# Layer 0 of a hybrid attention block: projection and attention as one written-out pipeline of 56 steps

## The chip, the cores and the metric

The kernel runs on one core of a Trainium2 chip. The metric is the device time of one execution in microseconds (us), the median of several. The core has TensorE (PE, matrix products and transposes, with its weight loads shown as PEld), VectorE (DVE), ScalarE (ACT), GpSimd (POOL) and SyncE (SP, which here issues most transfers), each with its own instruction order, tied together by semaphores that the kernel sets and waits for by hand. Matmul results land in PSUM, here one tile PB of eight banks with 512 float32 columns each; everything else lives in SBUF.

## The reference

Two transformer layers on 512 latent and 256 context tokens, width 1024, all in float32. Layer 0 (the part that is changed) projects the modulated tokens and runs two kinds of attention over all 768 tokens, or for context queries over the 256 context tokens:

```python
aq, ak, av, bq, bk, bv = jnp.split(h @ w_in, splits, axis=-1)
bq = rms_norm(bq.reshape(b, s, B_HEADS, HEAD_DIM), qk_g[0])      # 8 query heads of 64
bk = rms_norm(bk.reshape(b, s, B_KV_HEADS, HEAD_DIM), qk_g[1])   # 2 key/value heads
# rotary embedding of the latent tokens' aq, ak, bq, bk; then
# differential attention, 4 heads with two maps each (values 128 wide):
p = softmax_f32(s)
a = (p[:, :, 0] - lam * p[:, :, 1]).astype(v.dtype)
o = rms_norm(jnp.einsum('bhqk,bkhe->bqhe', a, v), sub_g) * (1.0 - lam_init)
# grouped-query attention, 8 heads, 4 to a key/value head:
s = jnp.einsum('bqgrd,bkgd->bgrqk', q, k) * (HEAD_DIM ** -0.5)
p = softmax_f32(s).astype(v.dtype)
```

Around it stand the modulation (`s_c @ w_mod[l] + b_mod[l]`, 24 chunks of 512 columns for both layers), the output projection with layer norm and router (stage C), a mixture of 32 experts with the two best per token, and layer 1, which has neighbourhood attention in place of the two kinds above.

## The kernel before, in words

Tokens are cut into NT = 6 tiles of 128: tiles 0 and 1 are context, 2 to 5 latent. HT holds the transposed modulated tokens, eight blocks of 128 features. A projection of a tile is eight accumulating matmuls (each is two instructions in float32), HT's block standing still and the weights WC passing.

Layer 0 runs as four phases, one after the other. Phase PA (`a0`) loops over the four differential heads, two to a pass of the loop on TensorE. For a head, `project_rows` (L516) projects q and k of six tiles (256 columns, L522); ACT copies them out, DVE rotates them (`rope`, L1473), TensorE transposes them back (L531), ACT writes them to QT and KTr. The values of the head are projected in two lots of three tiles (L538), the second one behind the first scores. Then `attention` (L555) walks six units (tiles 2, 0, 3, 4, 5, 1): scores of the two maps (L580) into banks 0 to 3, maxima on DVE (L1521), exp on ACT (L1069), weighing of the two maps on DVE (L1532 to L1534), transposes of the weights (L598) into banks 4 and 5, copies to PT by ACT and DVE, values (L614) into bank 6 or 7, output by DVE (L1558). After that come phase KV (keys and values of the grouped-query heads, 256 columns), phase QP (all eight query heads, 512 columns, into QQ), and phase PBB (`b0`): a loop of four passes over pairs of heads, twelve units each, one head per unit; the transposes of a unit are issued before the values of the unit ahead of it.

Of the 24 modulation chunks, 20 are computed beside this (`late_mod`, L484): SP loads a chunk of w_mod (2 MB) into the single buffer LATE when the chunk before it is used (semaphore `late_used`, L355), TensorE multiplies it (64 instructions, L475), DVE adds it to MODR (L1424). PA takes four chunks per head, KV and QP two each. SP's order also holds the weights of the next head (L424), and POOL copies a table of 3.7 MB once the first six projections are through (L1283).

## Time and profile before

| what | us |
|---|---|
| median of 3 runs (2394.35 to 2398.01) | 2394.6 |
| profiled execution, its own time | 2412.16 |
| its span, first to last instruction | 2410.4 |
| layer 0, phase PA with the first tile's start (52.5 to 359.2) | 306.7 |
| layer 0, phases KV and QP (359.2 to 452.0) | 92.8 |
| layer 0, phase PBB (452.0 to 607.7) | 155.7 |
| TensorE busy over the span | 1991.1 (83%) |
| DVE, ACT, POOL busy over the span | 649.0, 467.8, 316.7 |

All durations below come from the profiled execution. A row of a timeline begins with the start, in microseconds from the span's start, and the time that the row's instructions took together; in square brackets stands how long the engine was idle before and which engine, tile and line released it. TensorE's matmuls overlap at their ends, so the distance of two starts is a little less than the time in the row. The granted clock is given as a share of full speed.

### The profile page before, as it was taken

How to read it: one execution, taken by the hardware profiler on the slowest of the kernel's cores; microseconds unless marked ns; L12 is line 12 of the kernel's file. 1: busy time of each engine (PE TensorE's matmuls, PEld its weight loads, DVE VectorE, ACT ScalarE, POOL GpSimd, SP SyncE). 2: the span in 40 equal slices, each digit the busy share in tenths (PEclk: the TensorE clock that was granted, in tenths of full speed). 3: DMA queues.
4: the chain of work that ended last, by engine and by line, in shares of the span. 5: the costliest groups of instructions: out<-in, count | busy, mean ns of one | idle time of the engine just before them, and what ended most of it. 6: DMA issues, size and time to landing. Idle time of an engine off the chain costs nothing.

```text
span 2410.4 us, 36386 instructions
## 1 busy us (share of the span) xinstructions
PE 1991.1 (83%) x13861; PEld 1138.6 (47%) x13861; DVE 649.0 (27%) x1569; ACT 467.8 (19%) x1097; POOL 316.7 (13%) x445
## 2 busy tenths in 40 slices
PE   4787888778984998999994699999984999999991
PEld 3676765456443333333331476776643333333330
DVE  2144443444565000000003521131274000000005
ACT  1122221334000111111112432232200111111111
POOL 0000002300001221221211210001001222221211
PEclk8898999899995999999997799999985999999995
DMA  9643344400304899999995111131413999999993
GB/s 286 213 132 112 120 135 134 144 0 0 122 27 162 342 419 419 420 421 417 414 418 185 56 43 30 30 107 30 174 38 148 389 420 419 419 415 413 412 373 107
DMA packets 155690, 546.29 MB, mean 227 GB/s; under 512 B 26097, under 2 KB 65065, under 8 KB 137825
## 3 DMA queue, kind: packets, MB, share of 16 engines
q1 hardware_dynamic: 135392, 494.29, 52.6%
q0 software_dynamic: 14352, 26.89, 3.3%
q10 hardware_dynamic: 5872, 24.07, 2.8%
q8 instruction: 54, 0.88, 0.2%
q14 instruction: 20, 0.16, 0.0%
HBM read 537.99 MB, written 32.49 MB: 237 GB/s over the span
## 4 chain that ended last, share of the span: by engine, by line
PE 55%; DMA 29%; DVE 7%; issue 4%; ACT 3%; SPq 1%; POOL 1%; ACTq 0%; POOLq 0%; DVEq 0%; PEld 0%; PEldq 0%
DMA BIG<-in_w 21%; PE PB L773 13%; PE PB L711 6%; DMA ROWS<-in_w_mod 4%; PE PB L614 4%; PE PB L580 4%; PE PB L672 4%; PE PB L522 3%; PE PB L796 3%; PE PB L598 3%; PE PB L661 2%; PE PB L664 2%; PE PB L781 2%; PE PB L475 2%; ACT BIG L1069 2%
## 5 line engine op out<-in xcount | busy, mean ns | idle before, releaser
L773 PE MATMUL PB<-BIG,HT 128*64 128x512 f32 x2048 | 458.6, 601 | 42.4 <-DMA BIG<-in_w 42.4
L773 PEld LDWEIGHTS PB<-BIG,HT 128*64 128x64 f32 x2048 | 143.4, 138 | 316.6 <-issue 265.6
L796 PE MATMUL PB<-BIG,HT 128*64 128x512 f32 x1024 | 233.9, 598 | 27.2 <-DVE HT L1765 25.9
L1759 DVE TENSOR_TENSOR HT<-HT,PB 128x256 f32<-128x256 f32 x64 | 27.0, 422 | 522.2 <-ACT HT L1135 522.2
L522 PE MATMUL PB<-BIG,HT 128*128 128x256 f32 (+1 forms) x576 | 157.1, 428 | 9.3 <-issue 5.8
L614 PE MATMUL PB<-BIG 128*128 128x128 f32 x1184 | 158.2, 280 | 4.7 <-ACT BIG L1079 4.7
L614 PEld LDWEIGHTS PB<-BIG 128*128 128x128 f32 x1184 | 144.2, 194 | 13.2 <-ACT BIG L1079 7.8
L796 PEld LDWEIGHTS PB<-BIG,HT 128*64 128x64 f32 x1024 | 73.9, 136 | 151.5 <-issue 147.6
L711 PE MATMUL PB<-BIG,HT 128*128 128x512 f32 x320 | 141.2, 600 | 0.0
L580 PE MATMUL PB<-BIG 64*128 64x128 f32 (+2 forms) x704 | 103.7, 423 | 38.1 <-ACT BIG L1069 26.3
L522 PEld LDWEIGHTS PB<-BIG,HT 128*128 128x128 f32 x576 | 110.3, 197 | 44.6 <-issue 32.1
L781 PE MATMUL PB<-BIG,HT 128*32 128x256 f32 x2176 | 124.5, 381 | 0.0
L598 PE MATMUL PB<-CO,BIG 128*128 128x128 f32 x592 | 93.2, 285 | 27.8 <-ACT BIG L1069 17.3
L1135 ACT ACTIVATE HT<-PB 128x256 f32<-128x256 f32 x64 | 24.6, 384 | 459.2 <-PE PB L773 459.2
L1516 DVE CUSTOM_DVE_ANT_0 BIG<-PB,BIG 128x512 f32<-128x512 f32 x64 | 44.3, 692 | 247.8 <-PE PB L580 246.6
L1324 POOL DMA_INDIRECT HT<-h_rows,IX x98 | 102.0, 1041 | 66.7 <-POOL IX L1321 52.1
L1333 POOL DMA_INDIRECT expert_rows<-OO,IY x98 | 97.9, 999 | 64.2 <-POOL IY L1330 52.5
L1330 POOL COPY IY<-IDX 128x2 int32 (+1 forms) x64 | 11.5, 179 | 664.4 <-ACT OO L1144 664.4
L1144 ACT ACTIVATE OO<-PB 128x512 f32<-128x512 f32 x64 | 38.2, 598 | 303.7 <-PE PB L800 202.4
L711 PEld LDWEIGHTS PB<-BIG,HT 128*128 128x128 f32 x320 | 61.2, 194 | 73.0 <-issue 73.0
L1079 ACT ACTIVATE BIG<-PB 128x512 f32<-128x512 f32 (+1 forms) x136 | 73.0, 537 | 102.1 <-PE PB L598 101.5
L598 PEld LDWEIGHTS PB<-CO,BIG 128*128 128x128 f32 x592 | 66.9, 144 | 53.0 <-ACT BIG L1064 20.9
(226 smaller groups left out, 2256.9 us busy)
## 6 DMA issues: line engine op xcount, KB each, us to landing
BIG<-in_w SPq DMA_DIRECT2D x192, 2048.0 KB, 19.0
ROWS<-in_w_mod SPq DMA_DIRECT2D x20, 2048.0 KB, 8.5
BIG<-in_w_in_odd SPq DMA_DIRECT2D x24, 512.0 KB, 6.2
OO<-expert_rows ACTq DMA_DIRECT2D x10, 1024.0 KB, 5.2
BIG<-in_w_mod SPq DMA_DIRECT2D x4, 2048.0 KB, 18.7
BIG<-in_w_in_even SPq DMA_DIRECT2D x12, 512.0 KB, 6.5
ROWS<-mod_rows SPq DMA_DIRECT2D x12, 512.0 KB, 7.4
h_rows<-OO ACTq DMA_DIRECT2D x10, 512.0 KB, 2.6
```

Source lines behind the costliest of these rows:

```text
L522: last = mm(PB[:, 6 + t % 2, 0:width], HT[:, k, P * t:P * (t + 1)], w[:, k, 0:width], start=k == 0, stop=k == KT - 1)
L580: last = mm(PB[:, banks[h] + b, at:at + n], (q if q is not None else QT)[half, n0:n0 + P], keys[half, first:first + n], start=True, stop=True)
L598: last = tr(PB[:, b, P * c:P * (c + 1)], src[:, P * j:P * (j + 1)], ident)
L614: last = mm(PB[:, 6 + u % 2, 0:P], PT[:, u % 2, j, :], v[:, kt_, :], start=j == 0, stop=j == len(js) - 1)
L672: last = mm(PB[:, bank, P * c:P * (c + 1)], HT[:, k, P * t:P * (t + 1)], w[:, k, 2 * P:3 * P], start=k == 0, stop=k == KT - 1)
L711: last = mm(PB[:, 2 * (n % 2) + h, 0:512], HT[:, k, P * t:P * (t + 1)], WO[h][:, k, :], start=k == 0, stop=k == KT - 1)
L773: last = mm(PB[CA * h:CA * (h + 1), 2 * u, :], XTA[u][:, at:at + CA], W13[u][:, :, k, 256 * h:256 * (h + 1)], start=k == 0, stop=k == KT - 1)
L781: last = mm(PB[CB * q:CB * (q + 1), 2 * u + 1, 0:256], XTB[u][:, at:at + CB], W13[u][:, :, k, P * q:P * (q + 1)], start=k == 0, stop=k == ...
L796: last = mm(PB[CA * h:CA * (h + 1), 6, :], HTA[u][:, at:at + CA], W2[u][:, f, 512 * h:512 * (h + 1)], start=f == 0, stop=f == 3)
L1079: fn(PT[:, u % 2, 0:n0, :], PB[:, 4 + (u % 2 if ph.local else 0), 0:P * n0].rearrange("p (j n) -> p j n", j=n0), ACT.Copy).then_inc(ph.s(" ...
L1324: po.indirect_dma_start(dst, None, h2_d[l].rearrange("t (a d) -> (t a) d", a=pieces), bass.IndirectOffsetOnAxis(ap=IX[:, u, a:a + 1], axis=0),
L1333: po.indirect_dma_start(y_d[l].rearrange("t (a d) -> (t a) d", a=pieces), bass.IndirectOffsetOnAxis(ap=IY[:, u, a:a + 1], axis=0), src, No ...
```

## The change

The four phases become one written-out sequence, without loops, on each engine (`even`, on PE, ACT and DVE). There are eight stages: four differential heads, then four pairs of grouped-query heads, one head of each key/value group in a pair. Step g (0 to 55) projects one tile (tile g mod 6 of stage g div 6), transposes back what was projected two steps before, and does attention of unit n = g - 8 with the scores of unit n + 1. A projection is 384 columns wide (q, k and values together) in the differential stages and in the first pair's stage, where the columns of k and values are those of the grouped-query heads; 128 (the two query heads) in the last three. A step with a paired unit does its two heads one after the other, with half of the projection between the parts of each.

Chunk n of the modulation goes behind projection n + 2, into spare columns of the same bank, and its load waits for the semaphore of the projection (`pj`) instead of `late_used`. Projections and their transposes share banks 6 and 7, the transposes of the weights use banks 4 and 5 in halves, and outputs stand in the last quarter of bank 4; so `trans` waits for the output before it (`att_o_out`). Weights are loaded by `stage_weights`. The norms of the differential heads (`squares` on ACT, `norm_heads` on POOL) move beside the first paired units. Layer 1 uses a copy of `attention` with the same instructions.

```diff
+        EVEN_T = [2, 0, 3, 4, 5, 1]
+        NHA, NPB = 4, 4
+        NSTAGE = NHA + NPB
+        NPROJ, NUNIT, NUA = NSTAGE * NT, NSTAGE * NT, NHA * NT
+        LAG = NT + 2
+        MOD_AT = 2
+        LAST_T = NUA + 2 * (NUNIT - NUA)
...
+            def stage_weights(st):
+                if st >= 2:
+                    sp.wait_ge(S("pj"), NT * (st - 1))
+                if st < NHA:
+                    parts = [(P * a, P, 512 * a + P * st) for a in range(3)]
+                else:
+                    parts = [(HD * h, HD, 1536 + 256 * h + HD * (st - NHA)) for h in range(2)]
+                if st == NHA:
+                    parts.append((P, 2 * P, 2048))
+                for dst, n, start in parts:
+                    sp.dma_start(WC[st % 2][:, :, dst:dst + n], we[:, :, start:start + n]).then_inc(S(f"we_loaded{st % 2}"), 16)
+            sp.wait_ge(S("first_used"), FIRST)
+            stage_weights(0)
+            stage_weights(1)
+            late(0, 5)
+            stage_weights(2)
+            late(5, 11)
+            stage_weights(3)
+            late(11, 17)
+            stage_weights(4)
...
+                def project(g, ks):
+                    st, t = divmod(g, NT)
+                    width = 3 * P if st <= NHA else P
+                    w = WC[st % 2]
+                    if ks[0] == 0:
+                        if t == 0:
+                            pe.wait_ge(S(f"we_loaded{st % 2}"), 48 * (st // 2 + 1) if st <= NHA else (48 * 2 + 32 if st == 5 else 48 * 3 + 32 if st == 6 else 48 * 2 + 64))
+                        if g >= 2:
+                            pe.wait_ge(S("qk_out"), g - 1)
+                    for k in ks:
+                        last = mm(PB[:, 6 + g % 2, 0:width], HT[:, k, P * t:P * (t + 1)], w[:, k, 0:width], start=k == 0, stop=k == KT - 1)
+                    if ks[-1] == KT - 1:
+                        if mod_at(g) is not None:
+                            pe.wait_ge(S("late_loaded"), (mod_at(g) + 1) * 16)
+                            last = mod_rows(6 + g % 2, 3 * P, LATE)
+                        last.then_inc(S("pj"), 1)
...
+                def trans(n, m):
+                    st, t = unit(n)
+                    c = part(n, m)
+                    if n < NUA:
+                        pe.wait_ge(S("a0_probs"), n + 1)
+                    else:
+                        pe.wait_ge(S("att_exp"), 2 * n + m + 1)
+                    if c:
+                        pe.wait_ge(S("att_o_out"), c)
...
+                def values(n, m):
+                    st, t = unit(n)
+                    c = part(n, m)
+                    pe.wait_ge(S("att_pt_a"), c + 1)
+                    pe.wait_ge(S("att_pt_d"), c + 1)
+                    nj = n_keys(t) // P
+                    for j in range(nj):
+                        last = mm(PB[:, 4, 3 * P:4 * P], PTE[:, c % 2, j, :], values_of(st)[:, j, :], start=j == 0, stop=j == nj - 1)
+                    last.then_inc(S("att_o"), 1)
...
+                for g in range(NPROJ + LAG):
+                    n = g - LAG
+                    if 2 <= g < NPROJ + 2:
+                        rotated_T(g - 2)
+                    if n >= 0:
+                        trans(n, 0)
+                    if 0 <= n + 1 < NUNIT:
+                        scores(n + 1)
+                    if n >= 0:
+                        values(n, 0)
+                    if g < NPROJ:
+                        project(g, range(4 if n >= NUA else KT))
+                    if g == NPROJ + 2:
+                        pe.wait_ge(S("qk_out"), NPROJ)
+                        pe.wait_ge(S("mod_added"), 12 + FIRST)
+                        mod_columns(1, 6)
+                    if n >= NUA:
+                        trans(n, 1)
+                        if g < NPROJ:
+                            project(g, range(4, KT))
+                        values(n, 1)
+                pe.wait_ge(S("att_o_out"), LAST_T)
...
-            w_free(PA)
             stage_a(0)
-            loop(PA, rows_iter(PA, 256, 2, 3, KTr, V))
-            pe.wait_ge(S("kv_loaded"), 16)
-            pe.wait_ge(S("mod_added"), 12 + FIRST)
-            mod_columns(1, 2)
-            project_rows(KV, 0, WC[0], 256, 1, [16, 17])
-            pe.wait_ge(S("kv_qk_out"), 6)
-            pe.wait_ge(S("wq_loaded"), 16 * 8)
-            project_rows(QP, 0, WQ, 512, 4, [18, 19])
-            QP.wait(pe, "qk_out", NT)
-            pe.nop(nofuse=True).then_inc(S("wo_free"), 1)
-            with pe.Fori(0, PBB.iters) as i:
-                pe.wait_ge(S("q_copied"), i + 1)
-                attention(PBB, i, BK, BV, QC)
+            even()
...
+                for g in range(NPROJ + LAG):
+                    n = g - LAG
+                    if 1 <= g <= NPROJ:
+                        take(g - 1)
+                    if 2 <= g < NPROJ + 2:
+                        give(g - 2)
+                    if n >= 0:
+                        transposed(n, 0)
+                    if 0 <= n + 1 < NUNIT:
+                        exps(n + 1, 0)
+                        exps(n + 1, 1)
+                    if n >= NUA:
+                        transposed(n, 1)
+                    if NUA <= n - 1 < NUA + NT:
+                        squares(n - 1 - NUA)
...
+            for g in range(NUA, NPROJ):
+                root("rms", g - NUA + 1, 0, 4 if g // NT == NHA else 2, MS)
+                if NUA <= g - LAG < NUA + NT:
+                    norm_heads(g - LAG - NUA)
...
+                for g in range(NPROJ + LAG):
+                    n = g - LAG
+                    if n - 1 >= NUA:
+                        outs(n - 1, 1)
+                    if 1 <= g <= NPROJ and n >= NUA:
+                        turn(g - 1)
+                    if n >= 0:
+                        transposed(n, 0)
+                    if 0 <= n + 1 < NUNIT:
+                        maxima(n + 1, 0)
+                        maxima(n + 1, 1)
+                    if n >= 0:
+                        outs(n, 0)
+                    if 1 <= g <= NPROJ:
+                        if n < NUA:
+                            turn(g - 1)
+                        turned(g - 1)
+                    if g == NPROJ + 2:
+                        next_columns()
+                    if 0 <= n + 1 < NUA:
+                        weigh(n + 1)
+                    if n >= NUA:
+                        transposed(n, 1)
+                outs(NUNIT - 1, 1)
```

On TensorE, in grouped-query attention before: scores of two heads (L580), then transposes (L598) of one unit ahead of the values (L614) of the last.

```order
L580 MATMUL PB<-BIG 128x512 [waits att_exp]
L580 MATMUL PB<-BIG 128x512
L580 MATMUL PB<-BIG 128x256 x2
L301 REGISTER_ALU [waits att_exp]
L598 MATMUL PB<-CO,BIG 128x128 [waits att_pt_d,att_pt_a]
L598 MATMUL PB<-CO,BIG 128x128 x5
L614 MATMUL PB<-BIG 128x128 [waits att_pt_d,att_pt_a]
L614 MATMUL PB<-BIG 128x128 x5
```

No projection stands among these rows, and the transposes wait for `att_exp` and for the copies of the transposes before (`att_pt_d`, `att_pt_a`).

The same place now: L539 transposes of the rotated tile, L569 transposes of the weights, L554 scores, L579 values, L529 the projection.

```order
L569 MATMUL PB<-CO,BIG 128x128 [waits att_o_out,att_exp]
L569 MATMUL PB<-CO,BIG 128x128 x5
L554 MATMUL PB<-BIG 128x512 [waits att_exp]
L554 MATMUL PB<-BIG 128x512
L554 MATMUL PB<-BIG 128x256 x2
L579 MATMUL PB<-BIG 128x128 [waits att_pt_d,att_pt_a]
L579 MATMUL PB<-BIG 128x128 x5
L529 MATMUL PB<-BIG,HT 128x128 [waits qk_out]
L529 MATMUL PB<-BIG,HT 128x128 x3
L569 MATMUL PB<-CO,BIG 128x128 [waits att_o_out,att_exp]
L569 MATMUL PB<-CO,BIG 128x128 x5
L529 MATMUL PB<-BIG,HT 128x128 x4
```

The scores of the next unit and the two halves of a projection stand between transposes and values, and each lot of transposes waits for `att_o_out`.

On TensorE, a projection with its chunk in a differential head before (L522 projection, L475 chunk, L531 transposes):

```order
L522 MATMUL PB<-BIG,HT 128x256 [waits a0_pj_out]
L522 MATMUL PB<-BIG,HT 128x256 x7
L486 ISA
L487 REGISTER_ALU [waits late_loaded]
L475 MATMUL PB<-ROWS 32x128 [waits mod_added]
L475 MATMUL PB<-ROWS 32x128 x31
L301 REGISTER_ALU
L531 MATMUL PB<-CO,BIG 128x128 [waits a0_rope]
L531 MATMUL PB<-CO,BIG 128x128
L522 MATMUL PB<-BIG,HT 128x256 [waits a0_pj_out]
L522 MATMUL PB<-BIG,HT 128x256 x7
```

Now, step 9 and the start of step 10 (L481 is the chunk):

```order
L554 MATMUL PB<-BIG 128x256 x2
L579 MATMUL PB<-BIG 128x128 [waits att_pt_d,att_pt_a]
L579 MATMUL PB<-BIG 128x128
L529 MATMUL PB<-BIG,HT 128x384 [waits qk_out]
L529 MATMUL PB<-BIG,HT 128x384 x7
L481 MATMUL PB<-ROWS 32x128 [waits late_loaded]
L481 MATMUL PB<-ROWS 32x128 x31
L539 MATMUL PB<-CO,BIG 128x128 [waits rope]
L539 MATMUL PB<-CO,BIG 128x128
L569 MATMUL PB<-CO,BIG 128x128 [waits att_o_out,a0_probs]
L569 MATMUL PB<-CO,BIG 128x128 x5
```

Attention (L569, L554, L579) stands between two projections, which are 384 wide, and the chunk comes after each projection of steps 2 to 21.

On DVE, a stretch of grouped-query attention before: L1558 the output, L1521 the maxima of the next unit, L1545 the copy of the transposes, L1555 the reciprocal of the sum.

```order
L1558 TENSOR_SCALAR OO<-PB,RCP 128x64
L301 REGISTER_ALU [waits att_max]
L1521 TENSOR_REDUCE NMX<-PB 128x1 [waits att_scores]
L301 REGISTER_ALU
L1545 COPY BIG<-PB 128x256 [waits att_o,att_probs_T]
L1555 RECIPROCAL RCP<-SUM 128x1 [waits att_exp,att_o_out]
L61 REGISTER_ALU
```

The rotation is not among them; it has gone ahead with the projections.

On DVE, a step of the paired heads now: L1527 and L1529 the output of the head before, L1463 to L1474 the rotation of the tile projected last, L1514 the copy of the transposes, L1495 the maxima of the next unit.

```order
L1527 RECIPROCAL RCP<-SUM 128x1 [waits att_o_out,att_exp]
L1529 TENSOR_SCALAR OO<-PB,RCP 128x64 [waits att_o,dve_steps]
L1463 TENSOR_TENSOR BIG<-BIG 128x128 [waits pj_out,rope]
L1464 TENSOR_REDUCE MS<-BIG 128x2 [waits dve_steps]
L1465 TENSOR_SCALAR MS<-MS 128x2 [waits dve_steps]
L1469 TENSOR_TENSOR BIG<-BIG 128x128
L1474 TENSOR_TENSOR BIG<-BIG 128x4x16 x2
L1514 COPY BIG<-PB 128x384 [waits att_probs_T]
L1495 TENSOR_REDUCE NMX<-PB 128x1 [waits att_scores,att_max] x2
L1527 RECIPROCAL RCP<-SUM 128x1 [waits att_o_out,att_exp]
L1529 TENSOR_SCALAR OO<-PB,RCP 128x64 [waits att_o,dve_steps]
L1485 TENSOR_TENSOR BIG<-BIG 128x128 [waits qk_T,dve_steps]
```

The first head's output (the second L1529) stands behind the two maxima, and the copy behind the rotation.

## Rows read from the trace of the kernel before

**Rows 1.** The windows by stage: length, busy us (instructions) per engine, granted clock, DMA.
```profile
452.00:607.70 155.70, 123.73 (x832) 94.80 (x833) 68.22 (x192) 63.71 (x149) 1.12 (x1) 0.92 0.08 27
...
52.50:607.70 555.20, 451.08 (x3651) 347.92 (x3651) 226.27 (x590) 153.60 (x431) 41.01 (x39) 0.94 0.35 112
```

**Rows 2.** The chain in order of time: start, us, what; modulation chunks.
```profile
66.34 8.52 DMA ROWS<-in_w_mod
...
86.96 20.35 DMA ROWS<-in_w_mod
...
305.28 9.20 DMA ROWS<-in_w_mod
```

**Rows 3.** TensorE's timeline, its waits: start, us, line, operation, idle before, releaser.
```profile
142.32 3.69 PE L522 MATMUL PB<-BIG,HT 128*128 128x256 f32 x16 [0.65 <-DVE OO L1558]
...
218.33 6.65 PE L522 MATMUL PB<-BIG,HT 128*128 128x256 f32 x16 [5.76 <-issue]
...
460.80 2.93 PE L580 MATMUL PB<-BIG 64*128 64x512 f32 x8 [1.57 <-ACT BIG L1069]
...
607.72 1.07 PE L692 MATMUL PB<-CO,OO 128*128 128x128 f32 x8 [1.02 <-DVE OO L1558]
```

**Rows 4.** TensorE's timeline in the first differential head.
```profile
54.45 3.72 PE L522 MATMUL PB<-BIG,HT 128*128 128x256 f32 x16 [1.89 <-ACT HT L973]
...
62.65 3.64 PE L475 MATMUL PB<-ROWS 128*32 128x128 f32 x64 [4.49 <-DMA ROWS<-in_w_mod]
...
74.99 1.95 PE L475 MATMUL PB<-ROWS 128*32 128x128 f32 x64 [0.86 <-DMA ROWS<-in_w_mod]
...
77.15 3.62 PE L522 MATMUL PB<-BIG,HT 128*128 128x256 f32 x16
...
80.60 0.38 PE L531 MATMUL PB<-CO,BIG 128*128 128x128 f32 x2
...
80.82 3.62 PE L522 MATMUL PB<-BIG,HT 128*128 128x256 f32 x16
```

**Rows 5.** TensorE's timeline in the 512-wide query projection.
```profile
422.39 7.03 PE L522 MATMUL PB<-BIG,HT 128*128 128x512 f32 x16
...
429.26 0.60 PE L531 MATMUL PB<-CO,BIG 128*128 128x128 f32 x4
```

**Rows 6.** TensorE's timeline in grouped-query attention, two latent heads and context.
```profile
476.30 1.56 PE L580 MATMUL PB<-BIG 64*128 64x512 f32 x8 [0.23 <-ACT BIG L1069]
...
477.79 0.87 PE L598 MATMUL PB<-CO,BIG 128*128 128x128 f32 x6
...
478.50 1.50 PE L614 MATMUL PB<-BIG 128*128 128x128 f32 x12
...
482.83 0.70 PE L580 MATMUL PB<-BIG 64*128 64x256 f32 x4 [0.23 <-ACT BIG L1069]
...
485.91 1.50 PE L614 MATMUL PB<-BIG 128*128 128x128 f32 x12
...
487.35 0.70 PE L580 MATMUL PB<-BIG 64*128 64x256 f32 x4
```

**Rows 7.** Groups by line and shape, 452 to 607 us: busy, mean ns, idle.
```profile
L1521 DVE TENSOR_REDUCE NMX<-PB 128x1 f32<-128x768 f32 x32 | 30.2, 953 | 39.1 <-PE PB L580 39.1
```

**Rows 8.** DVE's timeline: weighing, a rotation with norm, multiplications.
```profile
196.14 1.02 DVE L1534 SCALAR_TENSOR_TENSOR BIG<-BIG,RCP 128x768 f32<-128x768 f32 x1
...
363.83 0.29 DVE L1483 TENSOR_TENSOR BIG<-BIG 128x128 f32<-128x128 f32 x1 [2.71 <-ACT BIG L1019]
...
365.17 0.29 DVE L1497 TENSOR_TENSOR BIG<-BIG 128x128 f32<-128x128 f32 x1
...
413.52 0.69 DVE L1483 TENSOR_TENSOR BIG<-BIG 128x512 f32<-128x512 f32 x1 [4.25 <-ACT BIG L1019]
...
420.82 1.13 DVE L1483 TENSOR_TENSOR BIG<-BIG 128x512 f32<-128x512 f32 x1 [2.78 <-ACT BIG L1019]
```

**Rows 9.** POOL's timeline beside the last DVE row.
```profile
420.11 1.29 POOL L1304 TENSOR_TENSOR OO<-OO,SUBG 128x512 f32<-128x512 f32 x1
```

More of the change, by code:

```diff
@@ L296, in s @@
             def s(self, what):
-                return S(f"att_{what}" if what in UNIT_STEPS else f"{self.family}_{what}")
+                return S(f"att_{what}" if what in UNIT_STEPS else f"{self.name}_{what}")
             def wait(self, eng, what, n):
-                eng.wait_ge(self.s(what), n + (self.before[what] if what in UNIT_STEPS else self.first))
-            def after(self, other):
-                for w in UNIT_STEPS:
-                    self.before[w] = other.before[w] + other.iters * other.nu * (other.maps if w in PER_MAP else 1)
-                return self
@@ L326, in build @@
-        PBB = Phase("b0", 4, [(t, s) for t in [2, 3, 4, 5, 0, 1] for s in range(2)], 1, False).after(PA)
-        KV, QP = Phase("kv", 1, [], 1, False), Phase("q0", 1, [], 1, False)
-        PN = Phase("n1", 8, [(t, s) for t in range(NCT, NT) for s in range(2)], 1, True).after(PBB)
+                eng.wait_ge(self.s(what), n + (self.before[what] if what in UNIT_STEPS else 0))
+            def jt(self, t):
+                return [2, 5, 0, 1] if t == NCT else [t - 1, t, 0, 1]
+        PN = Phase("n1", 8, [(t, s) for t in range(NCT, NT) for s in range(2)])
@@ L556, in scores, with attention @@
+            def attention(ph, i, keys, v):
                 def scores(u):
                     t = ph.units[u][0]
-                    n0 = P * (t - (NCT if ph.local else 0))
-                    if ph.maps == 2:
-                        banks = [ph.region(u, 0), ph.region(u, 1)]
-                        if u >= 1:
-                            ph.wait(pe, "exp", (ph.nu * i + u) * 2)
-                    else:
-                        banks = [ph.region(u, 0), ph.region(u + 1, 0)]
-                        if ph.local and u >= 4:
-                            ph.wait(pe, "max", ph.nu * i + u - 2)
-                        if not ph.local and u >= 2:
-                            ph.wait(pe, "exp", ph.nu * i + u)
@@ L578, in scores @@
+                    if u >= 4:
+                        ph.wait(pe, "max", ph.nu * i + u - 2)
+                    a, b = (P * j for j in ph.jt(t)[0:2])
+                    pieces = [(0, a, P), (P, b, P), (256, 0, CTX)]
+                    for at, first, n in pieces:
                         for h in range(2):
                             half = slice(HD * h, HD * (h + 1))
-                            last = mm(PB[:, banks[h] + b, at:at + n], (q if q is not None else QT)[half, n0:n0 + P],
-                                      keys[half, first:first + n], start=True, stop=True)
@@ L582, in scores @@
-                            if (b, at, first, n) == pieces[-1]:
+                            last = mm(PB[:, banks[h], at:at + n], QT[half, n0:n0 + P], keys[half, first:first + n], start=True, stop=True)
+                            if (at, first, n) == pieces[-1]:
                                 last.then_inc(ph.s("scores"), 1)
@@ L1220, in half @@
                     body(i)
[L1222 to L1241 removed]
+            even()
             stage_c(0)
@@ L1289, in root @@
                 tt(src[:, lo:hi], src[:, lo:hi], MHALF[:, 0:hi - lo], ALU.pow).then_inc(S(f"{what}_root"), 1)
-            def roots(what, count):
-                with po.Fori(0, count) as n:
-                    root(what, n + 1, 0, 2, MS)
             def norm_heads(t):
```

528 lines of the change are left out of this document (209 added, 319 removed).

## Prediction

> **What bounds the kernel now.** I read the chain that ended last first: TensorE ends most of it, DMA the next part, and the expert weights, which the change leaves alone, are most of the DMA part. So only the stretch that is rewritten counts: layer 0 from the first projection to the last attention output. The windows by stage give it 555.2 us, with TensorE busy for 451.1 of them at a mean granted clock of 0.94, DVE for 226.3 and ACT for 153.6; its last part, grouped-query attention, has 155.7 [rows 1]. The reader is to see some 104 us in which TensorE does nothing and nobody else is the bound either.
>
> The chain in order of time and TensorE's timeline tell where these holes are. A modulation chunk (2 MB, one buffer) is asked for when the chunk before it is used up; the chain has 8.52 us for the first such load and 9.20 for the last of the eight that have no heavier traffic beside them (their mean is 8.38), and 20.35 for the one that meets POOL's table copy [rows 2]. At a head's start in grouped-query attention TensorE waits 1.57 us for an exp with nothing to do beside it, and where the body of two heads repeats, 5.76 us are put to "issue" [rows 3]. The arithmetic stays; what can be won is holes.
>
> **Prices on TensorE.** Matmuls are pipelined, so I take start to start. Projecting a 256-wide tile: 77.15 to 80.60, 3.45; its two transposes 0.22; a modulation chunk 1.95 [rows 4]. 512 wide: 422.39 to 429.26, 6.87 [rows 5]. The new 384-wide projection stands in no row; its bounds are these two, and I take the middle, 5.16 (an estimate). Attention of a latent tile (768 keys): scores of two heads or maps 1.49, six transposes 0.71, values 1.44 [rows 6]. A context tile (256 keys): scores 0.64 (0.70 less the 0.06 that start to start takes off), and by the third of the matmuls 0.27 and 0.48. The 128-wide projection has 16 instructions like the twelve of the values: 1.92 (estimate).
>
> **The change part by part**, by the 56 steps g; the unit in attention is n = g - 8. A step is named by the tiles of n and of n + 1, whose scores stand in it.
>
> Steps 0 to 7, filling. The start stays at 54.45 [rows 4]: same work ahead, same first weights. Two projections to 64.8; step 2 (0.22 + 5.16 + 1.95) to 72.1. From here a step is its load: 8.38, 0.18 of hand-over, and 1.95, so 10.51; steps 3 to 5 end at 103.6. Now three transfers start at once, as one count releases them: chunk 4, the stage-2 weights, POOL's table. I take the 20.35 of the load that met the table, with 0.18 and 1.95: step 6 ends at 126.1. Step 7 is 10.51 and 2 more for the weights that stand before its chunk: 138.6. Bounds of these two steps: 21 us with no contention; 46 if the table's 12 delays one chunk and the weights (1.5 MB, so three quarters of 8.38: 6.3) delay both.
>
> Steps 8 to 21 carry one chunk each. TensorE needs 0.22 + 0.71 + 1.49 + 1.44 + 5.16 + 1.95 = 10.97 in a latent-to-latent step, 10.1 (to context) and 9.6 (from context) in the others, where the load decides with 10.51. Four at 10.97 and ten at 10.51 are 149; two more sets of weights in the queue at 2 us each: 153, to 291.6. DVE fits: two maxima of 0.953 [rows 7], an output, a rotation of 1.3 and a weighing (1.02 and two small operations [rows 8]) are over some 7.7 us into the step; their transposes come in the next.
>
> Steps 22 to 31, no chunks. Eight with a wide projection: 4 x 9.02 + 2 x 8.16 + 2 x 7.62 = 67.6. In six the rotation has two tables and a norm, some 3 us of DVE where the small one has 2 [rows 8]; in two short steps the weighing is then 0.9 late: 1.8. In step 30, which projects 128 columns, DVE's sequence decides (7.3), in step 31 TensorE (4.4). Sum 81.1, to 372.7.
>
> Steps 32 to 47, two single heads after each other with half a projection between. Here the change adds a wait: the transposes of a head wait for the output of the head before, as outputs now share a bank with them; before, a head's transposes ran ahead of the last head's values. Queued behind that wait on TensorE are scores, values and projection; DVE and ACT wait for these. From the end of values by way of DVE to the next matmul a row has 0.65 [rows 3]: a hole in every step. Then 0.71 + 1.49 + 1.44 reach 4.3 and half a projection 5.3; the second transposes need the first head's output, which stands on DVE behind the two maxima (2.95 to 4.85), so 5.45: a hole of 0.2. With 0.71 + 0.96 + 1.44 the step is 8.55. In the same way to context 8.0, from context 6.7. Sixteen steps: 2 x 46.5 + 31.8 = 124.8, to 497.5. The rotation before the copy on DVE (1.34 us to its sum [rows 8]) is hidden by the transposes and scores; without that cover a step grows by at most this.
>
> Steps 48 to 55 project nothing. Latent to latent stays near 8.25 with about 2 us of holes, the others are 6.85 and 6.4, the last 4.5: together 54.4, to 551.9. Two latent heads take 6.53 today (476.30 to 482.83 [rows 6]): here the new order is slower by 1.7 a step.
>
> On SP the output weights and the rows of the next stage move behind the last projection. They have the 54 us of those eight steps; the nearest rows are loads of 8 to 20 us. I cost them nothing. The instructions of layer 1 and of the experts stay.
>
> The stretch ended at 607.72 [rows 3]; less 551.9 that is 55.8. One allowance, for the low clock: the last steps have the idle share of today's grouped-query attention, whose clock is 0.92 [rows 1], so 8% of 54.4; and in the filling a chunk after a wait may take 3.64 for 1.95, as at 62.65 [rows 4]. Together 6: a gain of 50. The profiled execution is 2412.16 us, 1.76 around its span of 2410.4, and becomes 2362; the median of the runs, 17.6 below it, becomes 2345.
>
> One row speaks against the change: a multiplication on DVE took 1.13 us at 420.82 and 0.69 at 413.52 [rows 8], while POOL multiplied a tile (1.29 us [rows 9]). In steps 33 to 38 POOL now does its norm beside the rotations; at 0.44 for each I take 2.6 us, hidden in the rotation's slack. The Trainium skill (SBUF — State Buffer, "Who interferes with whom") has it that such a DVE operation and a POOL operation take turns on one port pair and the loser is blocked for the whole instruction; the row agrees in kind, and the worst case by that rule is rival 3.
>
> **Rivals.**
> 1. Nothing overlaps in the paired steps: scores 1.49, two heads of transposes, copy, values and output (0.71 + 0.6 + 1.44 + 0.65 = 3.4 each) and 1.92 of projection, 10.2 for 8.55. Sixteen latent steps, and eight of context tiles at 1 us, cost 34: gain 16, 2379. For it: the new wait. Against: scores and half projections stand in just these gaps.
> 2. Weights delay the chunks: three stage loads by 6.3 each where I took 2, and 5 more by the table's longer bound: 18, gain 32, 2363. For it: the 20.35 [rows 2]. Against: a chunk is asked for ahead of the weights.
> 3. POOL blocks DVE for two of its multiplications in each of six steps: 6 x 2 x 1.29, 15 us less some slack, gain 36, 2359. The page of the Trainium skill named above is what speaks for it; against it, one row of six shows a loss, of 0.44.
> 4. Slower: the holes in each of the 24 paired steps bring TensorE to its low clock there. Their work, about 140 us at 2.4 GHz, takes twice as long at 1.2; if half of it is hit, 70 more: 2415. It decides from 36% of it on. For it: scores of 2.93 at 460.80 after a wait of 1.57 [rows 3]. Against: 1.49 at 476.30 after a wait of 0.23 [rows 6], and the forecast's holes are 0.2 to 1 us.
> 5. The pipeline does not hold: a hand-over more than priced, 1 us, in each of the 48 steps with attention, and the time is the old one. Against: the rows have 0.2 to 0.65 for whole hand-overs.
>
> **How the numbers follow.** Forecast 0.58, rivals 0.14, 0.12, 0.05, 0.07, 0.04. The forecast's own spread: contention 13 down and 20 up, the wide projection 10 either way (it hides behind chunks in 20 of 30), clock 6: 2325 to 2368. The range takes in rivals 2 and 3 and reaches rival 1: 2322 to 2378. Below 0.2% (4.8 us) a change can't be told from none here. Faster 0.89 (forecast, rivals 1 to 3), same 0.03, slower 0.08 (rival 4 and the worse part of 5).
>
> **What would show it.** Right: projections of 16 instructions in about 5.2 us; steps 8 to 21 of 10.5 to 11 us with the chunk as their last wait; paired latent steps of 8.5; no "issue" wait; the last output near 552. Wrong: chunk loads well above 9 us after step 8; transposes that wait over 1 us for outputs; scores near 2.9 us; a next stage that waits for its rows.

## The result, and the profile after

The changed kernel takes 2378.57 us (median of 4 runs, 2375.39 to 2381.25), the kernel before in the same series 2394.47 (2393.40 to 2398.01): a ratio of 0.9923, interval 0.9896 to 0.9949, a gain of 15.9 us by the medians and of 18 by the ratio. In a later series it gains 20.6 (e9). The forecast was 2345, with a range of 2322 to 2378 and a gain of 50. Faster was right; the size was wrong by a factor of three, and the time lies just above the range. Two executions of the series below, one of e6 (2780.89 us) and one of the kernel before (5320.86 us), ran in a slower state and are left out of every median and count.

The two traces that stand side by side do not show 15.9 us. The traced execution went from 2412.16 to 2378.01 us, by 34.2. So there are two questions: why the traced gain is 34 and not 50, and why the runs gained only half of what the traces show.

For the first, the windows of the changed kernel by the stages of the forecast (length, busy us of the engines, granted clock, share of the DMA queues, GB/s); before had one stretch of 553.3 us from the first projection to the last output.

```profile
56.42:145.50 89.08, 64.62 (x533) 39.50 (x533) 14.60 (x44) 7.88 (x30) 1.87 (x3) 0.87 0.65 207
145.50:296.60 151.10, 145.27 (x1436) 96.79 (x1432) 66.24 (x168) 39.74 (x126) 0.00 (x0) 1.00 0.65 217
296.60:380.80 84.20, 78.62 (x397) 51.67 (x393) 55.18 (x155) 29.09 (x90) 6.81 (x7) 1.00 0.07 14
380.80:507.90 127.10, 109.82 (x837) 91.31 (x837) 81.76 (x255) 53.93 (x176) 32.01 (x40) 1.00 0.02 6
507.90:570.95 63.05, 45.33 (x269) 33.27 (x267) 25.30 (x78) 17.57 (x46) 0.69 (x1) 0.87 0.39 136
sum 514.53, PE 443.66 PEld 312.53 DVE 243.06 ACT 148.22 POOL 41.39; mean PE 88.73 PEld 62.51 DVE 48.61 ACT 29.64 POOL 8.28
```

Step by step, in us:

| steps | forecast | trace after |
|---|---|---|
| 0 to 7, filling | 84.2 | 89.1 |
| 8 to 21, with chunks | 153.0 | 151.1 |
| 22 to 31 | 81.1 | 84.2 |
| 32 to 47, pairs with projections | 124.8 | 127.1 |
| 48 to 55, pairs alone | 54.4 | 63.1 |
| sum (forecast: and 6 for the clock) | 503.5 | 514.5 |

The middle held within some 3 us in each part. The two ends did not, and they are the two stretches whose granted clock is 0.87 instead of 1.00. TensorE's timeline shows the prices: the wide projection takes 5.26 from start to start (170.72 to 175.98; forecast 5.16), and a paired latent step 8.50 (491.60 to 500.10; forecast 8.55). The hole in front, forecast at 0.65, is 0.43 us; there the transposes (L569) wait for DVE's output (L1529).

```profile
170.72 5.33 PE L529 MATMUL PB<-BIG,HT 128*128 128x384 f32 x16
175.98 1.95 PE L481 MATMUL PB<-ROWS 128*32 128x128 f32 x64
```

```profile
491.60 0.85 PE L569 MATMUL PB<-CO,BIG 128*128 128x128 f32 x6 [0.43 <-DVE OO L1529]
492.38 1.56 PE L554 MATMUL PB<-BIG 64*128 64x512 f32 x8
493.87 1.60 PE L579 MATMUL PB<-BIG 128*128 128x128 f32 x12
495.31 1.06 PE L529 MATMUL PB<-BIG,HT 128*128 128x128 f32 x8
...
497.98 1.58 PE L579 MATMUL PB<-BIG 128*128 128x128 f32 x12
...
500.10 0.85 PE L569 MATMUL PB<-CO,BIG 128*128 128x128 f32 x6 [0.43 <-DVE OO L1529]
```

The next stage, the output projection of layer 0, begins at 570.95 us where before began at 607.72 [rows 3]. It takes 132.7 us from there to the first matmul of the routing (703.67), and before took 131.0. Its first transposes take 1.94 us and its first wide projection 15.4 us (575.56 to 590.96), because the clock is still low: windows of these two stretches have a granted clock of 0.50 and 0.89, and 1.00 from the second projection on.

### The profile page after: what moved, and what is told of

It reads as the page before. It is cut to its first block, busy times and chain, and to the rows that moved or that the text cites. A ratio compares the mean times of both kernels' runs of the same rounds, so it can differ in the third digit from the quotient of the medians.

```text
span 2376.2 us, 35462 instructions
## 1 busy us (share of the span) xinstructions
PE 1986.7 (84%) x13669; PEld 1104.0 (46%) x13669; DVE 667.5 (28%) x1683; ACT 464.0 (20%) x1139; POOL 317.0 (13%) x457
## 4 chain that ended last, share of the span: by engine, by line
PE 55%; DMA 31%; DVE 9%; issue 3%; ACT 1%; SPq 1%; POOL 1%; DVEq 0%; ACTq 0%; POOLq 0%
DMA BIG<-in_w 23%; PE PB L780 12%; PE PB L718 6%; DMA ROWS<-in_w_mod 5%; PE PB L529 4%; PE PB L679 4%; PE PB L579 3%; PE PB L803 3%; PE PB L668 3%; PE PB L640 2%; PE PB L671 2%; PE PB L788 2%; PE PB L481 2%; PE PB L554 2%; PE PB L569 2%
## 5 line engine op out<-in xcount | busy, mean ns | idle before, releaser
L529 PE MATMUL PB<-BIG,HT 128*128 128x384 f32 (+1 forms) x768 | 201.6, 413 | 5.0 <-ACT BIG L1022 3.3
L529 PEld LDWEIGHTS PB<-BIG,HT 128*128 128x128 f32 x768 | 125.5, 193 | 64.7 <-issue 4.8
L1567 DVE CUSTOM_DVE_ANT_0 BIG<-PB,BIG 128x512 f32<-128x512 f32 x64 | 44.3, 692 | 248.3 <-PE PB L618 247.0
L579 PE MATMUL PB<-BIG 128*128 128x128 f32 x672 | 95.3, 289 | 13.8 <-DVE BIG L1514 12.8
L579 PEld LDWEIGHTS PB<-BIG 128*128 128x128 f32 x672 | 83.0, 196 | 32.7 <-issue 17.0
L718 PEld LDWEIGHTS PB<-BIG,HT 128*128 128x128 f32 x320 | 61.2, 194 | 73.7 <-issue 73.7
L788 PEld LDWEIGHTS PB<-BIG,HT 128*32 128x32 f32 x2176 | 67.2, 110 | 47.9 <-issue 7.0
L1030 ACT ACTIVATE BIG<-PB,NMX 128x768 f32<-128x768 f32 (+1 forms) x96 | 72.0, 754 | 86.1 <-DVE NMX L1495 86.1
L1495 DVE TENSOR_REDUCE NMX<-PB 128x1 f32<-128x768 f32 (+1 forms) x96 | 70.4, 774 | 60.0 <-PE PB L554 58.7
L679 PEld LDWEIGHTS PB<-BIG,HT 128*128 128x128 f32 x768 | 87.0, 192 | 0.4
```

Of the source, the lines that this page charges most:

```text
L529: last = mm(PB[:, 6 + g % 2, 0:width], HT[:, k, P * t:P * (t + 1)], w[:, k, 0:width], start=k == 0, stop=k == KT - 1)
L579: last = mm(PB[:, 4, 3 * P:4 * P], PTE[:, c % 2, j, :], values_of(st)[:, j, :], start=j == 0, stop=j == nj - 1)
L679: last = mm(PB[:, bank, P * c:P * (c + 1)], HT[:, k, P * t:P * (t + 1)], w[:, k, 2 * P:3 * P], start=k == 0, stop=k == KT - 1)
L718: last = mm(PB[:, 2 * (n % 2) + h, 0:512], HT[:, k, P * t:P * (t + 1)], WO[h][:, k, :], start=k == 0, stop=k == KT - 1)
L788: last = mm(PB[CB * q:CB * (q + 1), 2 * u + 1, 0:256], XTB[u][:, at:at + CB], W13[u][:, :, k, P * q:P * (q + 1)], start=k == 0, stop=k == ...
L1030: fn(PR[:, n % 2, m, 0:n_keys(t)], PF[:, 1024 * m:1024 * m + n_keys(t)], ACT.Exp, bias=NMX[:, n % 4, m:m + 1], accum_out=SUM[:, n % 4, m:m ...
```

## The experiments

All times are medians of the runs of one series, and each ratio is to the kernel before, run beside it on the same chip. The chips differ by some us: where kernels of two series are compared by their medians, the difference of the ratios stands beside it.

| kernel | median us | ratio | interval |
|---|---|---|---|
| changed kernel | 2378.6 | 0.9923 | 0.9896 to 0.9949 |
| e1 before again | 2398.0 | 1.0008 | 0.9986 to 1.0029 |
| e2 table copy late | 2365.2 | 0.9863 | 0.9836 to 0.9889 |
| e3 banks for paired outputs | 2358.6 | 0.9833 | 0.9807 to 0.9860 |
| e4 norms late | 2372.4 | 0.9894 | 0.9867 to 0.9921 |
| e5 before, table copy late | 2395.4 | 1.0000 | 0.9985 to 1.0015 |
| e6 the three edits | 2334.3 | 0.9751 | 0.9722 to 0.9780 |
| e7 and dense last steps | 2327.1 | 0.9719 | 0.9693 to 0.9744 |
| e8 banks, last steps only | 2364.7 | 0.9870 | 0.9836 to 0.9904 |
| e9 changed kernel again | 2379.8 | 0.9911 | 0.9888 to 0.9935 |
| e10 as e8, again | 2370.7 | 0.9880 | 0.9856 to 0.9904 |

**The kernel before, a second time (e1).** No edit.

> The kernel before, unchanged, traced a second time. Theory A (the 17.6 us by which the first traced execution of before lay above its median sat in layer 0 and should not have been carried into the forecast): the trace has a span of 2393 to 2397 us, and layer 0, from the first projection to the last attention output, takes about 538 us where the first trace has 553; what follows it keeps its 1803 us within 4 us. Theory B (the 17.6 us sat in a later stage): layer 0 takes 553 us again and what follows is some 17 us shorter. Theory C (a traced execution is always that much longer): the span is 2408 us or more again.

The second trace has a span of 2391.0 us. Layer 0 runs from 56.64 to 592.58 us: 535.9, where the first trace had 553.3. What follows takes 1798.4 us, where it took 1802.7. Theory A holds, though the span is 2 us below its 2393 to 2397 and what follows layer 0 0.6 us below its bound. TensorE's timeline shows where the first trace lost most of it (L475 is the modulation chunk, L538 the projection of the values, L692 the next stage). First the kernel before in its first trace, then in the second:

```profile
84.95 1.95 PE L475 MATMUL PB<-ROWS 128*32 128x128 f32 x64 [0.52 <-DMA ROWS<-in_w_mod]
...
107.44 3.64 PE L475 MATMUL PB<-ROWS 128*32 128x128 f32 x64 [11.13 <-DMA ROWS<-in_w_mod]
```

```profile
84.69 1.95 PE L475 MATMUL PB<-ROWS 128*32 128x128 f32 x64 [0.80 <-DMA ROWS<-in_w_mod]
86.58 0.44 PE L531 MATMUL PB<-CO,BIG 128*128 128x128 f32 x2
...
90.53 5.52 PE L538 MATMUL PB<-BIG,HT 128*128 128x128 f32 x48
95.98 1.96 PE L475 MATMUL PB<-ROWS 128*32 128x128 f32 x64
```

```profile
592.58 1.06 PE L692 MATMUL PB<-CO,OO 128*128 128x128 f32 x8 [1.02 <-DVE OO L1558]
```

The fourth chunk is used at 95.98 us without a wait; its load was asked for at 86.70, when the third was used up, and landed 9.1 us later. In the first trace the same load took 20.35 us [rows 2], and its chunk came at 107.44 after a wait of 11.13. From the third chunk to the fourth it is 11.3 us here and 22.5 there; the chunk behind the wait then takes 3.64 us at the low clock instead of 1.96, and its transposes follow later too. So some 13 of the 17.3 us are this one load with the slow chunk behind it. Another 2.5 were lost before the load was asked for (from the first projection to the third chunk it is 30.50 there and 28.05 here; the first chunk takes 3.64 us there), and the last 1.7 lie behind and were not traced. The table copy starts 4.1 us after the load in both: the load was asked for at 86.96 and the copy was issued at 91.05 in the first, 86.70 and 90.79 here. What decides between the two outcomes stays open.

**The table copy, in the kernel before (e5).**

```diff
-            po.wait_ge(S("a0_pj"), NT)
+            po.wait_ge(S("a0_pj"), 4 * NT)
```

> The kernel before, with POOL's table copy started after the last differential head's projections (24) and not after the first's (6). Of 17 executions of before beside the first four runs, three took 2408.8 to 2409.9 us and the rest 2390.8 to 2398.2. Theory A (in those the chunk load that is under way when the table copy starts at about 91 us is caught by it, 20 us instead of 9, and this is the 17.6 us of the first traced execution): no execution of this kernel is above 2400 us, no chunk load is above 10 us, the median is 2395 us within 2. Rival B (the two groups have another cause): one or two of six are again at 2404 us or more. Rival C (the copy costs before some us in every execution): all executions below 2390 us.

None of 12 executions is above 2400.5 us, and no chunk load on the chain of the trace above 9.4 but the first, which comes behind the first weights and has 10.77. Of the 56 executions of before in the series of the experiments 14 took 2402 to 2411 us; were the copy not the cause, 12 of 12 below would come about once in thirty times by this rate, and once in twelve by that of the same chip (3 of 16). The border at 2402 is drawn by hand, as some executions stand at 2400 to 2401. The median does not move, as is to be expected if three in four executions never met the copy. The result speaks for theory A and does not prove it: that all executions of the long group are of this kind is concluded from these counts. Layer 0 takes 539.7 us in this trace, so the two traces without the caught load have 536 and 540.

**The table copy, in the changed kernel (e2).**

```diff
-            po.wait_ge(S("pj"), NT)
+            po.wait_ge(S("pj"), MOD_AT + NLATE)
```

> The changed kernel with POOL's table copy started after the last chunk's projection (22 projections) and not after 6. Theory A (the copy is what stretched the chunk load of step 6 from about 8.5 to 21.9 us, and steps 6 and 7 are a chain of loads): that load takes 8.3 to 9.5 us, the chunk of step 7 ends near 133 us instead of 145.5, and the whole is 12 us faster, about 2366 us. Rival B (the stage-2 weights, which are asked for by the same count, delay it just as much): the load still takes over 15 us and the time moves by less than 6 us. Rival C (the copy costs the same where it is put now, beside the weights of later stages): load short, gain under 4 us.

Here the time falls by 13.4 us (by the ratios 14.4), with layer 0 at 500.4 us instead of 514.5. The chain in order of time (start, us, what), first of the changed kernel, then of this one:

```profile
97.67 9.12 DMA ROWS<-in_w_mod
...
109.60 21.88 DMA ROWS<-in_w_mod
```

```profile
108.06 8.13 DMA ROWS<-in_w_mod
...
118.25 9.62 DMA ROWS<-in_w_mod
```

The load of step 6 takes 21.88 us beside the copy and 8.13 without it. The stage-2 weights, released by the same count, still stand in front of the next load and cost it 1.5 us at most (9.62). Rivals B and C fall. POOL's and the chunk's queues in the changed kernel show the order: the chunk is asked for at 109.60 and POOL issues the copy at 109.88.

```profile
109.88 1.87 POOL L1260 DMA_DIRECT2D rpb_skewed<-in_na_rpb  x3 [108.94 <-PE PB L481]
```

All six traces of kernels with this trigger (the changed kernel, e3, e4, e8, e9, e10) have a load of 21.2 to 22.7 us there. What happens to before in some executions (one of four, if the long group is of this kind) happens to the changed kernel in every traced one: one count now releases the next chunk, the weights and the copy together.

**Banks of their own for the paired outputs (e3).** Outputs of paired units go to bank 6 or 7, whichever the step's projection does not use. Transposes wait only for the outputs of the differential heads, and the transposes of the rotated tile come after the scores, but in the last step of a stage.

```diff
-                        pe.wait_ge(S("att_o_out"), c)
+                        pe.wait_ge(S("att_o_out"), min(c, NUA))
...
-                        last = mm(PB[:, 4, 3 * P:4 * P], ...
+                        last = mm(PB[:, o_bank(n), 3 * P:4 * P], ...
```

> The changed kernel, with the outputs of the paired heads in banks 6 and 7 (the one that the step's projection does not use), so that the transposes of a head no longer wait for the output before it; the transposes of the rotated tile come after the scores but in the last step of a stage. The changed kernel's trace has 10.3 us of TensorE's waits for outputs in steps 32 to 47 and 11.5 us in steps 48 to 55. Theory A (the shared bank is what these steps lose): 15 us of the 21.8 go, layer 0 ends near 556 us instead of 571, the time is about 2363 us. Rival B (the wait only hides the next one, for copies and exps): those waits grow by as much, and the time stays within 4 us of 2378.

It gives 20.0 us (by the ratios 21.6), more than theory A's 15. In the trace layer 0 takes 500.5 us instead of 514.5, and the next stage 129.4 instead of 132.7. Steps 32 to 47 take 122.3 us instead of 127.1 and steps 48 to 55 52.6 instead of 63.1, so most of the gain lies where no projection fills the waits. What TensorE waits for (line, releaser: us in total, times, longest), steps 32 to 47, then 48 to 55 of the changed kernel, then steps 32 to 47 with the edit:

```profile
PE PB L569 <- DVE OO L1529: 10.3, 20, 0.9
PE PB L579 <- DVE BIG L1514: 6.8, 8, 2.0
```

```profile
PE PB L569 <- DVE OO L1529: 10.8, 15, 1.8
PE PB L579 <- DVE BIG L1514: 6.0, 10, 0.9
```

```profile
PE PB L592 <- issue: 10.2, 8, 2.5
PE PB L592 <- ACT BIG L1054: 1.5, 5, 0.5
PE PB L547 <- DVE OO L1547: 1.1, 2, 0.5
```

The waits for outputs, 21 us in all, are gone but for 1.1 us in these steps and about as much behind them. A part comes back in front of the values (L592), which the profile puts down to no one; these are mostly the steps of the norms, the next experiment (with the norms moved too, 2.5 us are left of the 10.2, e6). In the last steps 8.7 us come back as waits for copies on ACT (e7). As the forecast had these holes in its 8.55, at 0.65, this edit explains no miss in steps 32 to 47; it shows what the added wait costs, together with the moved transposes of the rotated tile. No run here leaves the wait out on the shared bank. The Trainium skill (PSUM — Partial Sum Buffer, "PSUM bank collisions raise a hardware error") has it that TensorE may not write a bank while DVE reads the same partitions of it, even at other columns; so the wait goes only where the bank changes.

**The same in the last five steps alone (e8, e9, e10).**

> The changed kernel with separate banks for the paired outputs only from step 51 on, the last five steps. Theory A (each hand-over of an output there costs TensorE 0.54 us, and 0.92 to 1.8 where a context tile or DVE's maxima come between): 4 us in these steps, and 2 more if TensorE's clock no longer falls there and behind; 2372 to 2375 us. Rival B (the steps are held by exps and copies): 2377 us or more.

2364.7 us is less than either theory had, 14 below the changed kernel, though its trace shows only 7.4 us (4.4 in layer 0, 3.3 behind). So both kernels were run again side by side.

> The changed kernel unchanged, to have it timed on one chip beside the next kernel, since the kernel with separate banks in the last five steps came out 14 us below it where 4 to 6 were expected and its trace shows 7.4. Theory A (the chips or days differ by some us and the two kernels by 6 to 8): 2370 to 2373 us on the chip of that run, or 2378 again and the next kernel at 2371. Rival B (the edit is worth 14 us, most of it not in its trace): 2378 us, and the next kernel 2365 again. In both the chunk load of step 6 takes 21 to 22 us in the trace, and no execution is more than 6 us from the median.

> Separate banks for the paired outputs in the last five steps, a second time, beside the changed kernel. Theory A: 6 to 8 us below it, as in the trace (4.4 in layer 0, 3.3 in the next stage, whose first projections then run at full clock). Rival B: 14 us below it.

Side by side they differ by 9.0 us (by the ratios 7.4): 2379.8 and 2370.7. In these traces layer 0 has 514.4 and 507.7 us, the next stage 132.8 and 131.0; 8.6 together. The ratios of e8 and e10 agree (0.9870 and 0.9880) where their medians differ by 6 us, so some 5 of the 14 us are put down to the chip of that series, which no run shows directly. Theory A of e9 and e10 is nearer, with 9 where it had 6 to 8. The edit takes one wait out of each hand-over. In e8's trace the next stage also begins at full clock: its first transposes take 1.07 us instead of 1.94, and its first projection 13.7 instead of 15.4. That the edit does this is not shown: e4's trace has the same 1.07 us and a next stage of 129.3 without it.

```profile
566.01 1.07 PE L706 MATMUL PB<-CO,OO 128*128 128x128 f32 x8 [0.79 <-DVE OO L1536]
568.02 1.06 PE L706 MATMUL PB<-CO,OO 128*128 128x128 f32 x8 [0.94 <-DVE HT L1627]
568.92 13.90 PE L725 MATMUL PB<-BIG,HT 128*128 128x512 f32 x32
582.66 1.04 PE L706 MATMUL PB<-CO,OO 128*128 128x128 f32 x8
```

**The norms moved behind the last projection (e4).** `squares` and `norm_heads` go from steps 33 to 38 to steps 49 to 54, in which DVE rotates nothing.

```diff
-                    if NUA <= n - 1 < NUA + NT:
-                        squares(n - 1 - NUA)
+                    if g > NPROJ and g - NPROJ - 1 < NT:
+                        squares(g - NPROJ - 1)
...
-                if NUA <= g - LAG < NUA + NT:
-                    norm_heads(g - LAG - NUA)
+            for t in range(NT):
+                norm_heads(t)
```

> The changed kernel with the norms of the differential heads (squares on ACT, POOL's multiplications) moved from steps 33 to 38 to the steps after the last projection, where DVE has no rotation. Theory A (POOL's multiplication blocks DVE's rotation): the second instruction of the small operations (0.93 us now) and the pair of multiplications (1.43 us now) take 0.2 and 0.4 us in every step, TensorE's waits for DVE's copy in steps 33 to 38 (1.2 to 2.0 us each, 5.9 us together) fall to 0.3 or less, and the time is 5 us shorter, about 2373 us. Rival B (the long DVE instructions have another cause, such as the tiles they rotate): they stay. Rival C (the cost moves with the norms): the steps after the last projection or the next stage get longer by as much, no gain.

It is 6.2 us faster (by the ratios 6.9), as theory A had it. In the traces steps 32 to 47 take 122.2 us instead of 127.1; of the rest, 3.4 us lie in the next stage, which begins at full clock there. DVE's timeline in the changed kernel, POOL's timeline beside it, then DVE's of the edited kernel in the same step:

```profile
403.58 0.28 DVE L1463 TENSOR_TENSOR BIG<-BIG 128x128 f32<-128x128 f32 x1
...
404.22 0.93 DVE L1465 TENSOR_SCALAR MS<-MS 128x2 f32<-128x2 f32 x1
...
405.27 1.43 DVE L1474 TENSOR_TENSOR BIG<-BIG 128x64 f32<-128x64 f32 x2
406.62 0.55 DVE L1514 COPY BIG<-PB 128x384 f32<-128x384 f32 x1
```

```profile
403.00 1.01 POOL L1274 TENSOR_TENSOR SUBMS<-SUBMS,MHALF 128x4 f32<-128x4 f32 x1
404.09 1.04 POOL L1276 TENSOR_TENSOR OO<-OO,SUBMS 128x512 f32<-128x512 f32 x1
405.21 1.26 POOL L1278 TENSOR_TENSOR OO<-OO,SUBG 128x512 f32<-128x512 f32 x1
```

```profile
404.62 0.28 DVE L1463 TENSOR_TENSOR BIG<-BIG 128x128 f32<-128x128 f32 x1
...
405.25 0.17 DVE L1465 TENSOR_SCALAR MS<-MS 128x2 f32<-128x2 f32 x1
...
405.53 0.37 DVE L1474 TENSOR_TENSOR BIG<-BIG 128x64 f32<-128x64 f32 x2
405.83 0.54 DVE L1514 COPY BIG<-PB 128x384 f32<-128x384 f32 x1
```

The small operation of 0.17 us (L1465) takes 0.93 and ends when POOL's multiplication of 512 columns does (405.15 and 405.13). The two multiplications behind it (L1474) take 1.43 for 0.37 and end 0.23 us after POOL's other one (406.70 and 406.47). The copy (L1514) then starts 3.04 us after the rotation's first product instead of 1.21, and the values wait for it: TensorE's waits for that copy in steps 32 to 47 fall from 6.8 to 1.3 us with the edit. POOL's power of 4 columns (403.00, 1.01 us) does not hold the first product (0.28 in both).

**All three, and the last steps denser (e6, e7).** e6 is e2, e3 and e4 together. e7 also puts, from step 51 on, the transposes of the second head before the values of the first; each head has its own output bank, ACT copies before it goes on to the exps, and DVE between its two maxima.

```diff
+                    if n >= DENSE:
+                        trans(n, 1)
                     if n >= 0:
                         values(n, 0)
```

> The changed kernel with the three edits together: table copy late, paired outputs in banks 6 and 7, norms late. Alone they gave 13.4, 20.0 and 6.2 us. Theory A (three separate losses): the gains add, 2339 us, at the least 2344, since the wait for DVE's copy that the norms cause stands in steps that the second edit also shortens. Rival B (they hide each other): 2350 us or more.

> The three edits, and from step 51 on the transposes of a pair's second head before the values of the first, with the two outputs in two banks and the copies ahead on ACT and DVE. Theory A (what the steps without projections still lose is the chain transposes, copy, values, which TensorE could fill with the other head): a latent step there takes 5.8 to 6.2 us instead of about 7, 4 to 6 us in all, and the stage behind begins at full clock; 4 to 7 us below the kernel with three edits. Rival B (exps on ACT or the maxima on DVE set the pace there): within 2 us of it.

e6 takes 2334.3 us: the gains add (13.4, 20.0 and 6.2 are 39.6; it is 44.3 below the changed kernel; by the ratios 42.9 and 41.2). With the dense steps (e7) it is 2327.1, 7.2 less again (by the ratios 7.7), where 4 to 7 were expected; in the traces layer 0 goes from 473.4 to 467.9 us. A latent step of two heads then takes 5.63 (508.01 to 513.64), less than the 6.53 of the kernel before [rows 6]:

```profile
508.01 0.82 PE L579 MATMUL PB<-CO,BIG 128*128 128x128 f32 x6
508.76 1.56 PE L564 MATMUL PB<-BIG 64*128 64x512 f32 x8
510.25 0.87 PE L579 MATMUL PB<-CO,BIG 128*128 128x128 f32 x6
510.96 2.84 PE L594 MATMUL PB<-BIG 128*128 128x128 f32 x24
513.64 0.82 PE L579 MATMUL PB<-CO,BIG 128*128 128x128 f32 x6
```

This kernel takes 2.8% less than before (interval 2.6 to 3.1).

## Why the prediction was wrong, point by point

**The step that failed most is the last of the sum: "the median of the runs, 17.6 below it, becomes 2345".** The forecast subtracted a gain, taken from the traced execution of before, from a median that this execution does not stand for. The traced layer 0 of 553.3 us contained an accident that most executions do not have; in e1, without it, the stretch is 535.9. A sum against that stretch gives 535.9 less 503.5, 32 us, and a time of 2362. The accident was among the rows quoted: the one load of 20.35 us among loads of 8 to 9 [rows 2], and the distance of 17.6 us between trace and median was noted. They were not put together. The load was even carried, rightly, into step 6 of the new kernel: there it is no accident, as all six traces of kernels with this trigger show.

From these 32 to the measured 16 (the stretch of 514.5 is 11.0 us longer than the 503.5, and 6.8 more lie behind it: 14.6 are left, and the traces of e1 and the changed kernel differ by 14.8):

- **Filling, 84.2 forecast, 89.1 measured.** Loads and order were right: 8.0 to 9.2 us per load, 21.88 for the one beside the copy, where 20.35 was taken. What was missed is mostly the clock: 12.1 us for the first two projections instead of 10.3, and chunks of 2.72 and 3.64 us for 1.95 in steps 5 and 6. The allowance had 1.7 us for it.
- **Steps 8 to 47** came out at 362.4 us for 358.9. The wide projection (an estimate from two bounds), the paired latent step, the step to a context tile (7.66 for 8.0) and from one (6.64 for 6.7) held. Step 31 did not: forecast as TensorE's at 4.4 us, it took 7.0 (373.83 to 380.79), with a wait of 1.70 for DVE's rotation (L1487) at its end. In steps 32 to 47 two errors partly cancel: without POOL's work beside them they take 122.2 (e4), 2.6 less than forecast, so the nearness of 127.1 to 124.8 is in part luck.
- **POOL beside the rotations: "hidden in the rotation's slack" was wrong.** Four steps waited 1.2 to 2.0 us for the copy behind the rotation, and moving the norms is worth 6.2 us, of which the trace has 4.9 in these steps (e4). Rival 3 had the mechanism, at 15 us and a chance of 0.05. The rule of the Trainium skill that stood beside it (SBUF — State Buffer, "Who interferes with whom") agrees with two of the rows of e4: DVE's instruction ends when POOL's multiplication does, or 0.23 us behind it. With a third it does not: by the rule POOL's power, issued first, should have held the first product too, which kept its 0.28 us.
- **Steps 48 to 55: 54.4 forecast, 63.1 measured.** A latent step at full clock took 8.50 for 8.25; those with a context tile beside them 0.5 to 1.3 more than their 6.85 and 6.4. Of the 8.7 us, 5.0 are two steps with matmuls at the low clock, 9.57 and 10.56 us for 6.85 and 8.25 (scores of 2.93 us at 541.03, as in rival 4, but in two steps of 24); 0.7 of this are the modulation's transposes (L487), which no term of the sum held. The allowance had 4.4 us for the clock; the other 3.7 us are waits that the sum had too short, as one of 1.82 us for an output at 520.46. The clock was low again at the start of the next stage, 3.3 us there, which "the instructions of layer 1 and of the experts stay" had left out.
- The rest is between traces: behind layer 0 the trace of the changed kernel is 6.8 us longer than e1's; 3.4 of it is the next stage, the other 3.4 lies in stages that the change leaves alone.

**The rivals.** The time of rival 1 (2379) is nearly the measured one, but its mechanism is not what happened: the paired steps take 8.50 us, not 10.2, and scores and half projections do overlap. Rival 2, the weights, cost 1.5 us at most in the load that e2 shows, and no later chunk load on the chain of the changed kernel passes 9.5. Rival 5's 1 us more per hand-over was not seen as a rule (waits for outputs of 0.43 to 0.92 us in steps 32 to 47), though two in steps 48 to 55 reach 1.82. The range ended at 2378 because the base was not among the unknowns; a bound for it, by the 17.6 us that were in sight, would have reached beyond 2378.6.

**What had been named as signs.** Right: projections of about 5.2 us, paired steps of 8.5, no unnamed wait where bodies repeat, chunks as the last wait. Wrong: the last output near 552 (the next stage begins at 570.95), and in steps 48 to 55 transposes that wait over 1 us (1.82, twice) and scores near 2.9.

## What to carry to other kernels

Before a gain is subtracted from a median, compare the traced execution with the median of the runs. Where they differ, find the row that is out of line in the trace, and ask whether it is in every execution: a gain counted against it may not be there to win. And where a rewrite gives several transfers one release, look which of them the critical path needs first; here one number in one wait was worth 13 us, where the whole rewrite had won 16.

## What the runs showed of the hardware

A chunk load of 2 MB that takes 8.1 us without the table copy takes 21.2 to 22.7 us when POOL's copy of 3.7 MB is issued 0.3 us after it. When the copy is issued 4.1 us after it, the load took 20.35 us in one traced execution and 9.1 in another. And beside POOL's 512-column multiplications (1.04 and 1.26 us) DVE's operations took 0.93 us for 0.17 and 1.43 for 0.37, ending with POOL's or 0.23 us behind it; a product of DVE beside POOL's power of 4 columns, which lasts as long (1.01 us), kept its 0.28 us.
